# One modulation chunk of look-ahead in the state-space stage, and a weight reload one unit later

## The chip, the core and the metric

The kernel runs on one core of a Trainium2 chip. The metric is the device time in microseconds. A core has five engines with their own instruction streams: PE (TensorE, matrix products), DVE (VectorE), ACT (ScalarE), POOL (GpSimd) and SP (SyncE, which here only issues transfers). They are held together by semaphores that this kernel sets and waits for by hand.

## What is computed

One inference step of a two-layer decoder trunk for 256 prompt tokens and 8 x 8 sample tokens (320 together), model width 1024. Layer 0 mixes with an S5 state-space model, layer 1 with sparse attention; each is followed by a gated convolutional MLP. Scale, shift and gate of every sub-layer come from a modulation, which is a product of silu(c) with a weight matrix (w_mod). Of the reference the lines that matter here, cut:

```python
def adaln(c, w, b, n):
    return jnp.split(jax.nn.silu(c) @ w + b, n, axis=-1)      # the modulation
...
bu_re, bu_im = cmul(z_re, z_im, einsum(u, b_re), einsum(u, b_im))
acc_re, acc_im, s_re, s_im = lax.associative_scan(combine, (a_re, a_im, bu_re, bu_im), axis=1)
y = einsum(s_re, c_re) - einsum(s_im, c_im) + d_skip * h
...
# compressed keys and values of the paged cache: e = 0 keys, e = 1 values
blocks = rows[:, idx] + pe
hid = gelu(einsum('bnlkd,ldh->bnkh', blocks, w1) + b1)
out = einsum('bnkh,hd->bnkd', hid, w2)
```

## The kernel before

The state-space stage is a loop of 16 units that carries three jobs side by side. In the terms used below, unit u has

- **inputs(u)** on PE (line 654, 8 products): the input projection of two state tiles into four PSUM banks;
- **modulation** on PE (line 536, 16 products a chunk): one chunk of 2048 KB of the modulation weights, two chunks in units 5, 9 and 13 (the second one at the end of the unit);
- **hidden(u)** on PE (line 672, 32 products): the hidden layer of the compression for one of 8 samples, for keys in units 0 to 7 and for values in units 8 to 15, out of 8 cache pages of 128 KB and of the weights w1 (1024 KB, one set for keys, one for values, in the same buffer);
- **compressed(u-1)** on PE (lines 685 and 688), its second layer;
- **outputs(f)** on PE (line 702), in even units from 2 on, for f = u/2 - 1: the output projection of the units u-2 and u-1;
- the **scan of unit u** on DVE: it reads the four banks against a cosine and a sine table, scans (line 1751), and rotates back (lines 1471 and 1729; the last of these posts s_ready). After an even unit DVE also reads y of outputs(f) (line 1724), and after some units it turns a finished modulation block (line 1693);
- the **tables** on POOL (lines 1369 to 1376) for the unit after next to the one that has just finished: POOL's first instruction after a unit of DVE has finished is at line 1348 (last states), and it starts on the next tables right behind it.

PE runs these in the order inputs(u), modulation, hidden(u), compressed(u-1), outputs(f), second modulation, and then inputs(u+1). inputs(u+1) waits until DVE has read the banks of unit u; outputs(f) waits for s_ready of unit u-1; DVE's y read waits for outputs(f).

All loads of this stage are issued by one queue, SP's, strictly in program order: a wait of SP holds back everything behind it. The chunks of weights go through a ring of three slots (ring, 3 x 2048 KB). `chunk(name)` waits until the chunk three places earlier has been used by PE, and issues the load. The pages go to two buffers (XT), so those of unit u wait for hidden(u-2) (`hid_mm`, u - 1). Loading the second w1 waits for hidden(7) (`hid_mm`, 8). For units 0 to 7 SP issues the pages of unit u, then the chunk of unit u; for units 8 to 15 the chunk of unit u and then the pages of unit u. The second w1 stands between the chunk and the pages of unit 8.

Behind the stage come the gated output product (glu, lines 495 to 507), two MLPs, the attention and its products; all their loads wait for semaphores of the work before them.

Of the kernel before, what the change touches and what calls it, by code (L numbers as in the profile page):

```python
# [17 lines left out]
D, SEQ, DB, DS, PAST, PAGE = 1024, 256, 8, 8, 1024, 128  # L18
# [33 lines left out]
def build_step(nc, dram):  # L52
# [8 lines left out]
    with ctx:  # L61
        sems = {}

        def S(name):
            if name not in sems:
                sems[name] = ctx.enter_context(nc.semaphore(name))
            return sems[name]

        def sb(name, cols, dt=F32, rows=P):
            return ctx.enter_context(nc.sbuf_tensor(name, [rows, cols], dt))  # L70


        consts = sb("consts_sb", sum(n for _, n in CONST))
        vec = sb("vec_sb", sum(n for _, n in VEC))
        x_sb = sb("x_sb", KT * T)

# [38 lines left out]
        mod = sb("mod", 112 * NB)[:, :].rearrange("p (m b) -> p m b", b=NB)  # L115
# [168 lines left out]
        units = 2 * 8  # L284
        for j in range(NMOD0):
            add_chunk(f"mod{j}", whole(dram["w_mod"][j]), "mod_mm", j + 1)
        mod_of_unit = []
# [56 lines left out]
        for n, (_, loads, _, _) in enumerate(stream):  # L344
            slot_count[n % RING] += 16 * sum(pg is None or pg % 2 == 0 for _, _, pg in loads)
            odd_count[n % RING] += 16 * sum(pg is not None and pg % 2 == 1 for _, _, pg in loads)
            landed.append(slot_count[n % RING])
            odd_landed.append(odd_count[n % RING])
# [45 lines left out]
        def _(sp):  # L394
            def page(i):

                return sp.value_load(pages[0:1, i:i + 1], min_val=0, max_val=dram["pool_v"].shape[0] - 1)  # L397

            def chunk(name):
                n = place[name]  # L400
                _, loads, _, _ = stream[n]
                if n >= RING:
                    _, _, used_by, used_at = stream[n - RING]
                    sp.wait_ge(S(used_by), used_at)
                for dst, src, pg in loads:
                    d = dst(ring[:, n % RING, :])
                    if pg is None:
                        sp.dma_start(d, src).then_inc(S(f"ring{n % RING}"), 16)
                    elif pg % 2 == 0:
                        s = dram[src][page(pg)]  # L410
                        if src == "pool_k":
                            s = s.rearrange("p (e n) -> p e n", e=2)
                        sp.dma_start(d, s).then_inc(S(f"ring{n % RING}"), 16)
# [17 lines left out]
                chunk(stream[n][0])  # L431
            sp.dma_start(w1, dram["cmp_w1"][0].rearrange("p (l n) -> p l n", n=P)).then_inc(S("w1_in"), 16)
            sp.wait_ge(S("pages_in"), 16)
            for u in range(units):
                e, b = u // DB, u % DB
                if u >= DB:
                    for j in mod_of_unit[u]:
                        chunk(f"mod{j}")
                if u == DB:
                    sp.wait_ge(S("hid_mm"), DB)  # L440
                    sp.dma_start(w1, dram["cmp_w1"][1].rearrange("p (l n) -> p l n", n=P)).then_inc(S("w1_in"), 16)
                if u == 1:
                    sp.wait_ge(S("bt_mm"), 4)
                elif u >= 2:
                    sp.wait_ge(S("hid_mm"), u - 1)
                for j in range(NPG):
                    sp.dma_start(XT[u % 2][:, 256 * j:256 * j + 256],  # L447
                                 dram["pool_cmp"][e][page(NPG * b + j)]).then_inc(S(f"xt{u % 2}_in"), 16)
                if u < DB:
                    for j in mod_of_unit[u]:  # L450
                        chunk(f"mod{j}")
            for name in ("mod23", "mod24", "glu0", "glu1"):
                chunk(name)
# [1687 lines left out]
```

## Time and profile before

| | |
|---|---|
| median of 3 runs | 1158.04 us (1156.51 to 1159.6) |
| profiled execution | 1158.94 us, of which the span from first to last instruction 1157.1 us |
| mean granted TensorE clock | 0.943 |
| busy share PE / DVE / ACT / POOL | 89% / 70% / 48% / 23% |
| first and last instruction of the unit loop on PE | about 48.5 us and 278.6 us |

All times are in microseconds from the start of the span unless ns stands with them. A timeline row has the start, the duration, the engine, the line, what is written from what, and how many instructions are merged; a bracket at the end gives how long the engine had stood idle just before and what ended that. A row of waits has the total waited, how many times and the longest one.

### The profile page before, as it was taken

How to read it: one execution, taken by the hardware profiler on the slowest of the kernel's cores; microseconds unless marked ns; L12 is line 12 of the kernel's file. 1: busy time of each engine (PE TensorE's matmuls, PEld its weight loads, DVE VectorE, ACT ScalarE, POOL GpSimd, SP SyncE). 2: the span in 40 equal slices, each digit the busy share in tenths (PEclk: the TensorE clock that was granted, in tenths of full speed). 3: DMA queues.
4: the chain of work that ended last, by engine and by line, in shares of the span. 5: the costliest groups of instructions: out<-in, count | busy, mean ns of one | idle time of the engine just before them, and what ended most of it. 6: DMA issues, size and time to landing. Idle time of an engine off the chain costs nothing.

```text
span 1157.1 us, 19138 instructions
## 1 busy us (share of the span) xinstructions
PE 1031.7 (89%) x6852; PEld 727.2 (63%) x6852; DVE 813.5 (70%) x1278; ACT 554.3 (48%) x1129; POOL 262.0 (23%) x395
## 2 busy tenths in 40 slices
PE   3579979998979999999789987889989599999995
PEld 1245646664647777777557864546667377777774
DVE  6897896999578878844574568764645778878534
ACT  3211111221747666654463436854446477666542
POOL 4276665580002112100100122013400012112000
PEclk8789989998989999999889987889999799999998
DMA  8855868988624444344512520027882143443441
GB/s 354 336 200 181 310 237 342 329 297 339 266 79 146 146 146 161 127 157 157 190 74 80 196 92 19 1 84 249 270 305 104 65 146 146 146 146 114 159 143 45
DMA packets 52528, 205.01 MB, mean 177 GB/s; under 512 B 7250, under 2 KB 36050, under 8 KB 41810
## 3 DMA queue, kind: packets, MB, share of 16 engines
q1 hardware_dynamic: 49362, 195.40, 46.5%
q0 software_dynamic: 3072, 8.39, 2.3%
q8 instruction: 54, 0.88, 0.3%
q14 instruction: 40, 0.33, 0.1%
HBM read 199.39 MB, written 4.38 MB: 176 GB/s over the span
## 4 chain that ended last, share of the span: by engine, by line
PE 69%; DVE 17%; DMA 5%; SPq 4%; ACT 3%; issue 2%; DVEq 0%; ACTq 0%
PE PS L495 17%; PE PS L504 17%; PE PS L507 16%; DVE space L1471 6%; PE PS L912 4%; PE PS L672 4%; DVE wk_sb L1471 3%; DMA ring<-w_mod 2%; PE PS L547 2%; SPq L397 2%; DVE space L1751 2%; DVE rinv L1475 1%; SPq L447 1%; PE PS L844 1%; PE PS L536 1%
## 5 line engine op out<-in xcount | busy, mean ns | idle before, releaser
L504 PE MATMUL PS<-space_rounded,lo 128*128 128x320 bf16 x1344 | 389.3, 309 | 2.0 <-DVE lo L1471 2.0
L507 PE MATMUL PS<-space,ring 128*128 128x320 bf16 x1344 | 383.0, 300 | 0.0
L1471 DVE TENSOR_TENSOR lo<-ring,space_rounded 128x1024 bf16<-128x1024 f32 (+1 forms) x172 | 205.7, 1200 | 197.8 <-ACT space_rounded L1014 196.1
L495 PE MATMUL PS<-space_rounded 128*128 128x320 f32 x1344 | 294.3, 341 | 20.8 <-DVE space L1471 20.8
L1014 ACT ACTIVATE space_rounded<-ring 128x1024 fp32r<-128x1024 f32 (+1 forms) x172 | 176.8, 1033 | 206.5 <-PE PS L504 202.8
L495 PEld LDWEIGHTS PS<-space_rounded 128*128 128x128 f32 x1344 | 212.5, 190 | 41.9 <-DVE space L1471 25.4
L504 PEld LDWEIGHTS PS<-space_rounded,lo 128*128 128x128 bf16 x1344 | 130.0, 97 | 82.0 <-issue 3.3
L507 PEld LDWEIGHTS PS<-space,ring 128*128 128x128 bf16 x1344 | 132.5, 99 | 39.5
L672 PE MATMUL PS<-space 128*128 128x256 f32 (+1 forms) x512 | 118.0, 389 | 8.0 <-DMA space<-pool_cmp 8.0
L672 PEld LDWEIGHTS PS<-space 128*128 128x128 f32 x512 | 97.0, 192 | 37.7 <-issue 22.0
L1574 DVE SCALAR_TENSOR_TENSOR space<-space,vec_sb 128x336 f32<-128x336 f32 x176 | 91.7, 565 | 1.9 <-ACT space L1056 0.6
L1399 POOL COPY conv_state<-space 128x4 f32<-128x4 f32 x44 | 30.0, 681 | 268.0 <-ACT space L1048 268.0
L1106 ACT ACTIVATE space<-PS,cmp_bias 128x252 f32<-128x252 f32 x16 | 7.5, 471 | 144.7 <-PE PS L672 144.6
L1471 DVE TENSOR_TENSOR space<-space 128x256 f32<-128x256 f32 (+6 forms) x196 | 66.5, 358 | 11.9 <-ACT space L1079 6.2
L536 PE MATMUL PS<-ring,silc 128*32 128x512 f32 x416 | 56.6, 667 | 18.1 <-DMA ring<-w_mod 17.0
L1316 POOL DMA_DIRECT2D ring<-pool_k x32 | 23.0, 720 | 147.5 <-issue 147.5
L1056 ACT ACTIVATE space<-space,vec_sb 128x336 f32<-128x336 f32 x88 | 54.0, 660 | 1.5
L1751 DVE TENSOR_TENSOR_SCAN space<-space 128x1280 f32<-128x1280 f32 x16 | 52.7, 3295 | 0.6
L1236 ACT ACTIVATE space<-PS 128x512 f32<-128x512 f32 (+1 forms) x56 | 31.4, 589 | 40.9 <-PE PS L865 20.6
L547 PE MATMUL PS<-space,consts_sb 128*128 128x320 f32 x64 | 27.5, 597 | 24.7 <-ACT space L961 24.7
L912 PE MATMUL PS<-ring,space 128*128 128x256 f32 x192 | 46.0, 383 | 2.8 <-ACT space L1236 1.9
L1373 POOL TENSOR_TENSOR x_sb<-space 128x512 f32<-128x512 f32 x30 | 47.8, 1593 | 2.4
(230 smaller groups left out, 1356.7 us busy)
## 6 DMA issues: line engine op xcount, KB each, us to landing
ring<-w_mod SPq DMA_DIRECT2D x22, 2048.0 KB, 10.0
ring<-w_up SPq DMA_DIRECT2D x22, 2048.0 KB, 8.1
ring<-w_down SPq DMA_DIRECT2D x16, 1408.0 KB, 6.0
space<-pool_cmp SPq DMA_DIRECT2D x128, 128.0 KB, 3.0
ring<-w_mod_kv SPq DMA_DIRECT2D x4, 2048.0 KB, 11.3
ring<-w_kv SPq DMA_DIRECT2D x3, 2048.0 KB, 8.7
ring<-w_glu SPq DMA_DIRECT2D x2, 2048.0 KB, 8.1
space<-w_mod SPq DMA_DIRECT2D x2, 2048.0 KB, 13.8
```

What stands on the lines that cost most here:

```text
L495: pe.matmul(out, wr[:, p % SPLIT, at:at + P], src[0][:, k, :], start=start, stop=False)
L504: mm = pe.matmul(out, lo[:, p % SPLIT, at:at + P], src[1][:, k, :], start=False, stop=False)
L507: return pe.matmul(out, ring_hi[:, n % RING, P * tile:P * tile + P], src[2][:, k, :], start=False, stop=stop)
L536: mm = pe.matmul(PS[32 * g:32 * g + 32, 5, :], silc[:, 2 * (j % 4) + k, :], w[:, k, g, :], start=(j % 4 == 0 and k == 0), stop=(j % 4 == 3 ...
L547: mm = pe.matmul(PS[:, 7, 0:T], C["ones"], h[:, k, :], start=(k == 0), stop=(k == KT - 1))
L672: mm = pe.matmul(PS[:, 6, at:at + 32 * n], w1[:, l, :], pages_of[:, :, l % 8, :], start=(l == 0), stop=(l == 15), skip_group_check=True)
L912: mm = pe.matmul(PS[:, 7, 0:256], ops[c][0], ops[c][1], start=(c == 0), stop=(c == len(ops) - 1))
L1014: act.activation(wr[:, p % SPLIT, 0:P * tiles], ring[:, n % RING, c:c + P * tiles], ACT.Copy).then_inc(S("hi_ready"), 1)
L1056: act.activation(CV[:, s, a, :], e[:, a, 0:CW], ACT.Identity, bias=conv_b[:, l, m:m + 1], scale=conv_w[:, l, m, 0:1]).then_inc(S(f"conv0_{ ...
L1471: return dve.tensor_tensor(out, a, b, op)
L1574: post(dve.scalar_tensor_tensor(out=CV[:, s, a, :], in0=XE[:, s, a, k:k + CW], scalar=conv_w[:, l, m, k:k + 1], in1=CV[:, s, a, :], op0=AL ...
L1751: post(dve.tensor_tensor_scan(zf, decay, zf, 0.0, ALU.mult, ALU.add), "scanned")
```

## The change

In the loop of SP over the units the chunk of the next unit is issued behind the pages of this one, in all 16 units. The chunk of unit 0 moves ahead of the loop, and so ahead of the pages of unit 0. The load of the second w1 moves from unit 8 to unit 9: behind the pages of unit 8 and the two chunks of unit 9, ahead of the pages of unit 9. It still waits for hidden(7). The instructions of the other engines, the ring, the page buffers and what is transferred stay as they are.

```diff
             sp.wait_ge(S("pages_in"), 16)
+            for j in mod_of_unit[0]:
+                chunk(f"mod{j}")
             for u in range(units):
                 e, b = u // DB, u % DB
-                if u >= DB:
-                    for j in mod_of_unit[u]:
-                        chunk(f"mod{j}")
-                if u == DB:
+                if u == DB + 1:
                     sp.wait_ge(S("hid_mm"), DB)
                     sp.dma_start(w1, dram["cmp_w1"][1].rearrange("p (l n) -> p l n", n=P)).then_inc(S("w1_in"), 16)
                 if u == 1:
...
                 for j in range(NPG):
                     sp.dma_start(XT[u % 2][:, 256 * j:256 * j + 256],
                                  dram["pool_cmp"][e][page(NPG * b + j)]).then_inc(S(f"xt{u % 2}_in"), 16)
-                if u < DB:
-                    for j in mod_of_unit[u]:
+                if u + 1 < units:
+                    for j in mod_of_unit[u + 1]:
                         chunk(f"mod{j}")
             for name in ("mod23", "mod24", "glu0", "glu1"):
                 chunk(name)
```

## Rows read from the trace of the kernel before

**Rows 1.** The page's chain that ended last, by engine.
```profile
PE 69%; DVE 17%; DMA 5%; SPq 4%; ACT 3%; issue 2%; DVEq 0%; ACTq 0%
```
**Rows 2.** Waits of PE from 48.5 to 196: total, times, longest.
```profile
PE PS L536 <- DMA ring<-w_mod: 10.5, 3, 6.3
PE PS L672 <- DMA space<-pool_cmp: 8.0, 2, 7.7
```
**Rows 3.** Waits of PE from 196 to 272, all of them.
```profile
PE PS L536 <- ACT lo L1000: 1.0, 1, 1.0
```
**Rows 4.** Timeline of SP's issues (start, duration): unit 0, unit 2 and unit 8.
```profile
22.35 10.36 SPq L447 DMA_DIRECT2D space<-pool_cmp  x8
...
62.70 7.96 SPq L447 DMA_DIRECT2D space<-pool_cmp  x8
70.70 0.43 SPq L408 DMA_DIRECT2D ring<-w_mod  x1
...
158.62 0.33 SPq L441 DMA_DIRECT2D space<-cmp_w  x1
159.72 8.06 SPq L447 DMA_DIRECT2D space<-pool_cmp  x8
```
**Rows 5.** Timeline of PE: prologue, units 0, 2, 8, 9, 11 and 13.
```profile
25.76 3.64 PE L536 MATMUL PS<-ring,silc 128*32 128x512 f32 x16 [5.31 <-DMA ring<-w_mod]
...
53.94 8.03 PE L672 MATMUL PS<-space 128*128 128x288 f32 x32
...
80.18 3.64 PE L536 MATMUL PS<-ring,silc 128*32 128x512 f32 x16 [6.32 <-DMA ring<-w_mod]
...
169.80 9.44 PE L672 MATMUL PS<-space 128*128 128x288 f32 x32 [7.71 <-DMA space<-pool_cmp]
...
181.83 1.35 PE L654 MATMUL PS<-space 32*128 32x320 f32 x8
...
207.99 1.35 PE L654 MATMUL PS<-space 32*128 32x320 f32 x8
...
231.96 1.35 PE L654 MATMUL PS<-space 32*128 32x320 f32 x8
```
**Rows 6.** Waits of DVE from 48.5 to 276, the largest group.
```profile
DVE space L1724 <- PE PS L702: 13.9, 4, 7.2
```
**Rows 7.** Timeline of POOL: first instruction after DVE's units 1, 2, 9 to 13, 15.
```profile
75.92 0.46 POOL L1348 TENSOR_TENSOR space<-space 128x18 f32<-128x18 f32 x2 [3.13 <-DVE space L1729]
...
89.02 0.46 POOL L1348 TENSOR_TENSOR space<-conv_state,space 128x18 f32<-128x18 f32 x2 [1.65 <-DVE space L1729]
...
194.34 0.46 POOL L1348 TENSOR_TENSOR space<-wk_sb 128x18 f32<-128x18 f32 x2 [11.47 <-DVE wk_sb L1729]
...
208.29 0.46 POOL L1348 TENSOR_TENSOR space<-space 128x18 f32<-128x18 f32 x2 [6.00 <-DVE space L1729]
...
222.27 0.46 POOL L1348 TENSOR_TENSOR space<-conv_state,space 128x18 f32<-128x18 f32 x2 [6.00 <-DVE space L1729]
...
235.40 0.46 POOL L1348 TENSOR_TENSOR space<-wk_sb 128x18 f32<-128x18 f32 x2 [1.65 <-DVE wk_sb L1729]
...
248.97 0.46 POOL L1348 TENSOR_TENSOR space<-space 128x18 f32<-128x18 f32 x2 [3.24 <-DVE space L1729]
...
274.76 0.48 POOL L1348 TENSOR_TENSOR space<-wk_sb 128x18 f32<-128x18 f32 x2 [12.21 <-DVE wk_sb L1729]
```
**Rows 8.** Line 1751 from 48 to 276: ns min/median/max, first and last start.
```profile
L1751 DVE TENSOR_TENSOR_SCAN space<-space x16: 2824/3251/3923, 56.2 to 268.6; 128x1280 f32<-128x1280 f32 x16
```
**Rows 9.** Transfers issued from 22 to 33, median time from issue to landing.
```profile
space<-pool_cmp SPq DMA_DIRECT2D x8, 128.0 KB, 13.4
```
**Rows 10.** Transfers issued from 62 to 70.7.
```profile
space<-pool_cmp SPq DMA_DIRECT2D x8, 128.0 KB, 2.1
```
**Rows 11.** The transfer issued from 158 to 159.
```profile
space<-cmp_w SPq DMA_DIRECT2D x1, 1024.0 KB, 4.9
```
**Rows 12.** Chunks into the ring from 48.5 to 276, time to landing.
```profile
DMA to landing us min/median/max: 7.7/8.9/13.9
```

## The prediction

> **What bounds the kernel now.** I read the chain that ended last first. Over the whole span it lies mostly on PE [rows 1], but a share is an average over stages, so the stage itself has to be read. Asked for the stretch up to 340 us, the chain goes through the loop of units in two manners: up to 196 us it alternates between SP's page issues, a chunk's landing, a modulation and a hidden(u); from 196 to 276 us it is DVE alone, row behind row. The waits of PE say the same: up to 196 it stood 10.5 us for chunks and 8.0 us for pages [rows 2], and from 196 to 272 for no transfer at all [rows 3].
>
> The cycle of the first half can be read off SP and PE. hidden(0) starts at 53.94 and lasts 8.03 [rows 5]; SP then issues the pages of unit 2 at 62.70, which takes it 7.96 us, and only then the chunk of unit 2, at 70.70 [rows 4]. That chunk is used at 80.18, after PE stood idle for 6.32 us [rows 5]. So a chunk comes 18 us after the hidden layer that let its pages go, while the pages are needed later than the chunk. Units 4 and 6 repeat this with smaller waits. At unit 8 the second w1 is issued after hidden(7), at 158.62, then the pages, in 8.06 us [rows 4], and hidden(8) starts at 169.80 after 7.71 us of waiting [rows 5].
>
> **What removes these waits.** In units 9 to 15 the stream of SP already reads chunk, pages, chunk, pages, with the chunk of u+1 ahead of the pages of u+1, so behind those of u. After the change it is the same stream there, but for w1. The change gives the first eight units the order of the second eight, and the second eight show what then limits: no transfer [rows 3]. A page set lands 2.1 us after its issue [rows 10], so some 10.5 us after hidden(u-2); PE needs it one whole unit (12 us) and a modulation later. The ring holds: chunk u+1 needs the slot of u-2, which was used before the pages of u could go. With two chunks in a unit the slot comes free with the modulation of the unit under way, while SP is still issuing pages. No wait is added there.
>
> **What is late next: DVE, with POOL beside it.** PE's cost of a pair of units is 231.96 - 207.99 = 23.97 us [rows 5], without a second modulation. DVE's is read from POOL, whose instruction at line 1348 starts as soon as DVE has finished a unit [rows 7]. From one end to the next:
> - an even unit that starts right behind its predecessor: 89.02 - 75.92 = 13.10 in the first half, 235.40 - 222.27 = 13.13 in the second;
> - an odd unit after a y read: 248.97 - 235.40 = 13.57;
> - an odd unit after a turned modulation and a y read: 222.27 - 208.29 = 13.98;
> - the last pair, whose second unit has no tables beside it: 274.76 - 248.97 = 25.79.
>
> So a pair costs DVE 26.7 us and PE 24: DVE sets the pace when loads don't. These intervals hold a cost that a simple count of idle time misses. Unit 9 ran from the end of inputs(9), 181.83 + 1.35, to 194.34 [rows 5, 7]: 11.1 us, with POOL idle for 11.47 before its end. A unit that starts together with POOL's tables takes 13.1. POOL too: its work between two of its marker rows is 222.27 - 208.29 - 6.00 = 7.98 when DVE started late, and 235.40 - 222.27 - 1.65 = 11.48 when both started together [rows 7]. The scan alone goes from 2.82 to 3.92 us [rows 8]. A DVE that no longer waits meets POOL every time, and gives back part of what it gains.
>
> **The sum.** Unit 1 of DVE ends at 75.92, before the first removed wait, and I leave it there. From it, in us: units 2, 4, 6 and 10 at 13.10 are 52.40; unit 12 at 13.13; units 3, 7, 9 and 13 at 13.57 are 54.28; units 5 and 11 at 13.98 are 27.96; unit 8, after a turned modulation but no y read, 13.6 (between the last two kinds, nearest the first); the last pair 25.79. Together 187.2, so the last unit ends at 263.1 instead of 274.76: **11.7 us** gained.
>
> **The second w1.** This is the part that costs something. Its issue waits for hidden(7) as before, but now stands behind two chunks in SP's stream. PE without load waits goes from inputs(2), 72.5, over three pairs of 23.97 and one second modulation of 1.9 to inputs(8) at about 146.3, so hidden(7) ends near 146. hidden(6) ends 13 us earlier, near 133; pages(8) are issued until 141.5 and the two chunks of unit 9 at 141.5 and 142. A chunk behind another one lands up to 13.9 us after issue [rows 12], so the pair is in at about 156. w1 lands behind it: alone it took 4.9 us [rows 11], and streamed behind a full queue half of what a second chunk adds, (13.9 - 8.9) / 2 = 2.5. So w1 lands between 158.4 and 161, and PE, which wants hidden(8) near 150, stands for 8 to 11 us. Does DVE feel it? From the start of hidden(8) to that of inputs(9) it took 181.83 - 169.80 = 12.0, plus 1.35 for inputs(9) [rows 5]; the idle time before it is in that, as this hidden(8) took 9.44 against 8.03 of hidden(0), which followed work. So unit 9 of DVE starts at 158.4 + 13.5 = 171.9 at the earliest bound and 174.5 at the other. Without the stall it would start at 75.92 + 94 (units 2 to 8) + 0.6 = 170.5. The loss is 1.4 to 4.0; below that, nothing if the two chunks land faster. I take the lower, 1.4, since w1 comes behind a running queue, not into an empty one. Pages(9), queued on SP behind w1, are needed only after hidden(8), modulation and inputs. Net **10.3 us**.
>
> **The prologue.** The chunk of unit 0 now waits on SP for the use of the second chunk, whose modulation runs from 25.76 to 29.4 [rows 5], with the pages of unit 0 behind it. These start to issue at about 30 instead of 22.35, take 10.4 us [rows 4] and land some us later; at 13.4 us of landing time, as before in the full queue [rows 9], the last would come at 53.7, just before hidden(0) at 53.94. The queue drains over that time, so I take nothing here; the bounds are 0 and 3 us. The chunk itself comes earlier. All behind the stage waits on semaphores of the work before it, so it shifts as a block; I cost that at nothing, with 2 us either way for the granted clock of the later stages (the three runs span 3.1 us).
>
> Forecast: 1158.94 - 10.3 = 1148.6 for the profiled execution; the median lies 0.9 below that execution, so **1147.7 us**.
>
> **A rule weighed.** The rows show that DVE and POOL delay each other by 2.0 and 3.5 us in a unit [rows 7]. The Trainium skill, "SBUF — State Buffer", section "SBUF: two separate sides", says the two engines share a port pair that is an exclusive lock held for the whole instruction, so the loser blocks fully rather than sharing bandwidth. The rows agree that both lose; by the rule DVE could be the one to wait each time, which is rival 3.
>
> **Rivals.**
> 1. All of PE's waits for loads come back, 18.5 us [rows 2]: 1139.5. For it: DVE's idle time came from them, as its y reads waited 13.9 us for PE [rows 6]. Against: the 13.1 against 11.1 us units. Chance 0.08.
> 2. w1 lands much later than 161. Each us costs one; the end equals the present one when it lands at 169.8, the start of hidden(8) now, and the kernel is slower by over 0.3% past 173.3, 27 us after its issue. For it: two chunks and the pages of unit 8 stand before it. Against: no chunk in the loop needed over 13.9 us [rows 12]. At 168 the time would be 1156, at 175 it is 1163. Chance 0.03 on the slow side, 0.07 for a partial loss (1152.5 to 1157).
> 3. DVE pays the whole collision, POOL's extra 3.5 us instead of 2.0 in a unit: 1.5 us more in seven units of the first ten (2, 3, 4, 6, 7, 9, 10) is 10.5 us, so 1158. Against: five intervals of 13.1 to 13.6 at the present pace. Chance 0.03.
> 4. The order does nothing, because pages queued behind a chunk arrive late instead: 1158. Against: units 10 to 15 run that order with no load wait [rows 3]. Chance 0.05.
>
> **How the numbers follow.** The forecast has 0.74, with 1143 to 1152.5 as its own range (1.4 to 4.0 us for w1, 0 to 3 for the prologue, 2 for the clock). 0.3% is 3.5 us, about what can be told from no change here. Faster by more: forecast 0.74, rival 1 and most of the partial rival 2 (0.05): 0.87. Within: rivals 3 and 4 and the rest of 2: 0.10. Slower: 0.03. The range 1141 to 1153 leaves out rivals 3 and 4 and the tails.
>
> **What would show it.** In the changed kernel PE has no wait for w_mod between 62 and 158, POOL's marker rows at line 1348 stand 13.1 to 14.0 apart from unit 2 on, PE has one wait of 8 to 11 us at hidden(8), released by cmp_w, and the last marker stands at 263 to 267. Wrong: marker intervals near 11 (rival 1) or 14.6 (rival 3), waits of line 672 for pages (rival 4), hidden(0) later than 54, or a later stage that doesn't shift.

## The result and the profile after

The changed kernel takes 1147.15 us (median of 4 runs, 1145.46 to 1149.51) against 1157.62 us before (4 runs, 1156.51 to 1159.6): 10.5 us less, a ratio of 0.9908 (95% interval 0.9889 to 0.9927). The forecast was 1147.7, within 1141 to 1153. The profiled execution took 1146.74 us (1148.6 foretold), with a span of 1145.1. In its rows all lines behind SP's loop stand one number lower: line 1347 is line 1348 of before, 671 is 672, 653 is 654.

The chain that ended last, by engine, on the page after (against [rows 1]):

```profile
PE 71%; DVE 23%; ACT 3%; DMA 1%; issue 1%; SPq 0%; DVEq 0%; ACTq 0%
```

DMA and SP's queue, 9% of the chain before, are down to 1%, and DVE has their place. The 1% is the landing of the second w1, 12.65 us from 145.72 on: the chain still passes through that one load; what it costs is measured below. The waits of PE from 48.5 to 196 us after (total, times, longest), against [rows 2]:

```profile
PE PS L653 <- DVE space L1470: 11.8, 3, 9.2
PE PS L671 <- DMA space<-cmp_w: 6.2, 1, 6.2
```

No wait for a chunk (10.5 us before) or for pages (8.0 us) is left. The longest of the three waits on DVE, 9.2, is the start of the loop, which was there before (7.6); the other two are new, and mean that PE ran into its limit, being a unit ahead of DVE. The one load wait is the new one, for the second w1. DVE's own waits in the loop are for PE alone; it never waits for a table of POOL's.

The timeline of POOL after, the instruction at line 1347 that starts as soon as DVE has finished a unit (units 1 to 9, and 15), against [rows 7]:

```profile
75.62 0.46 POOL L1347 TENSOR_TENSOR space<-space 128x18 f32<-128x18 f32 x2 [3.13 <-DVE space L1728]
88.77 0.46 POOL L1347 TENSOR_TENSOR space<-conv_state,space 128x18 f32<-128x18 f32 x2 [1.65 <-DVE space L1728]
102.33 0.46 POOL L1347 TENSOR_TENSOR space<-wk_sb 128x18 f32<-128x18 f32 x2 [3.24 <-DVE wk_sb L1728]
115.47 0.46 POOL L1347 TENSOR_TENSOR space<-space 128x18 f32<-128x18 f32 x2 [1.65 <-DVE space L1728]
129.47 0.46 POOL L1347 TENSOR_TENSOR space<-conv_state,space 128x18 f32<-128x18 f32 x2 [6.00 <-DVE space L1728]
142.59 0.46 POOL L1347 TENSOR_TENSOR space<-wk_sb 128x18 f32<-128x18 f32 x2 [1.65 <-DVE wk_sb L1728]
156.17 0.46 POOL L1347 TENSOR_TENSOR space<-space 128x18 f32<-128x18 f32 x2 [3.24 <-DVE space L1728]
169.81 0.48 POOL L1347 TENSOR_TENSOR space<-conv_state,space 128x18 f32<-128x18 f32 x2 [3.24 <-DVE space L1728]
184.02 0.46 POOL L1347 TENSOR_TENSOR space<-wk_sb 128x18 f32<-128x18 f32 x2 [6.25 <-DVE wk_sb L1728]
...
264.14 0.47 POOL L1347 TENSOR_TENSOR space<-wk_sb 128x18 f32<-128x18 f32 x2 [12.20 <-DVE wk_sb L1728]
```

From unit 1 to unit 8 the ends stand 13.15, 13.56, 13.14, 14.00, 13.12, 13.58 and 13.64 us apart, the pace that the second half already had. The last unit ends at 264.14 instead of 274.76: 10.6 us earlier.

The second w1, in the issues of SP after (start, duration, how many):

```profile
133.55 8.10 SPq L446 DMA_DIRECT2D space<-pool_cmp  x8
141.99 0.81 SPq L408 DMA_DIRECT2D ring<-w_mod_kv  x2
145.72 0.33 SPq L440 DMA_DIRECT2D space<-cmp_w  x1
```

the time from issue to landing, for the second of the two chunks and for w1:

```profile
ring<-w_mod_kv SPq DMA_DIRECT2D x1, 2048.0 KB, 13.4
space<-cmp_w SPq DMA_DIRECT2D x1, 1024.0 KB, 12.6
```

and what PE makes of it (inputs(8), its modulation, hidden(8), inputs(9)), against the rows from 169.80 on in [rows 5]:

```profile
147.89 1.35 PE L653 MATMUL PS<-space 32*128 32x320 f32 x8 [1.83 <-DVE space L1470]
149.17 3.09 PE L535 MATMUL PS<-ring,silc 128*32 128x512 f32 x16
158.41 10.50 PE L671 MATMUL PS<-space 128*128 128x288 f32 x32 [6.16 <-DMA space<-cmp_w]
...
171.50 1.35 PE L653 MATMUL PS<-space 32*128 32x320 f32 x8
```

w1 took 12.6 us behind the two chunks, where it took 4.9 alone [rows 11]: the second chunk, issued at about 142.4, was in at about 155.8, and w1 2.5 us behind it. DVE noticed it by 1.99 us at the y read and 0.70 at the banks of unit 9 (timeline of DVE after):

```profile
171.72 0.55 DVE L1723 SCALAR_TENSOR_TENSOR space<-space,vec_sb,PS 128x320 f32<-128x320 f32 x1 [1.99 <-PE PS L701]
172.97 1.49 DVE L1470 TENSOR_TENSOR wk_sb<-PS,x_sb 128x1280 f32<-128x1280 f32 x1 [0.70 <-PE PS L653]
```

### The profile page after: what moved, and what is told of

It reads as the page before. It is cut to its first block, busy times and chain, and to the rows that moved or that the text cites. A ratio compares the mean times of both kernels' runs of the same rounds, so it can differ in the third digit from the quotient of the medians.

```text
span 1145.1 us, 19139 instructions
## 1 busy us (share of the span) xinstructions
PE 1029.7 (90%) x6852; PEld 724.9 (63%) x6852; DVE 817.6 (71%) x1278; ACT 555.1 (48%) x1129; POOL 271.2 (24%) x395
## 4 chain that ended last, share of the span: by engine, by line
PE 71%; DVE 23%; ACT 3%; DMA 1%; issue 1%; SPq 0%; DVEq 0%; ACTq 0%
PE PS L494 17%; PE PS L503 17%; PE PS L506 16%; DVE space L1470 7%; PE PS L911 4%; DVE wk_sb L1470 4%; PE PS L671 3%; DVE space L1750 3%; PE PS L843 2%; PE PS L546 2%; DVE rinv L1474 2%; DVE PS L1470 1%; PE PS L864 1%; PE PS L828 1%; PE PS L878 1%
## 5 line engine op out<-in xcount | busy, mean ns | idle before, releaser
L671 PEld LDWEIGHTS PS<-space 128*128 128x128 f32 x512 | 97.5, 193 | 36.2 <-issue 13.4
L1750 DVE TENSOR_TENSOR_SCAN space<-space 128x1280 f32<-128x1280 f32 x16 | 55.3, 3454 | 0.5
L1372 POOL TENSOR_TENSOR x_sb<-space 128x512 f32<-128x512 f32 x30 | 50.3, 1678 | 2.3
L1470 DVE TENSOR_TENSOR space<-PS,consts_sb 128x8 f32<-128x8 f32 (+5 forms) x69 | 27.2, 408 | 29.6 <-PE PS L735 17.1
```

Source lines behind the costliest of these rows:

```text
L671: mm = pe.matmul(PS[:, 6, at:at + 32 * n], w1[:, l, :], pages_of[:, :, l % 8, :], start=(l == 0), stop=(l == 15), skip_group_check=True)
L1372: tab(pool.tensor_tensor(tabl[:, :, 0:SEQ], pt1.rearrange("p (i t) -> p i t", i=2), pt2.rearrange("p (i t) -> p i t", i=2), op))
L1470: return dve.tensor_tensor(out, a, b, op)
L1750: post(dve.tensor_tensor_scan(zf, decay, zf, 0.0, ALU.mult, ALU.add), "scanned")
```

## The experiments

Theory A, from the prediction: the gain is the order of pages and chunks in the first eight units; after it DVE sets the pace, at units that are 2 us longer for POOL's tables beside them; the place of w1 and the prologue are worth next to nothing. The rivals stand with each run. Ratios are to the kernel before, run on the same chip as the variant.

### The changed kernel again

> The changed kernel once more, on the chip of the next three runs, as their yardstick: 1147 us (1145.5 to 1149.5), the last unit of DVE ending at 264 us. Both theories say the same here.

1147.53 us (6 runs), ratio 0.9912 (0.9891 to 0.9934), against 1156.97 before on this chip, so 9.4 us less. It is the yardstick for the next three. Its markers after units 1 and 15, and its hidden(8):

```profile
75.77 0.47 POOL L1347 TENSOR_TENSOR space<-space 128x18 f32<-128x18 f32 x2 [3.32 <-DVE space L1728]
...
263.18 0.46 POOL L1347 TENSOR_TENSOR space<-wk_sb 128x18 f32<-128x18 f32 x2 [12.22 <-DVE wk_sb L1728]
```

```profile
157.62 9.59 PE L671 MATMUL PS<-space 128*128 128x288 f32 x32 [6.36 <-DMA space<-cmp_w]
```

PE's wait for w1 is the same here, 6.4 us, but the modulation before it took 1.92 us and not 3.09, hidden(8) 9.59 and not 10.50, and from the end of unit 1 to that of the last unit DVE took 187.4 us, where it took 188.5 in the first profile.

### w1 back in its old place

```diff
-                if u == DB + 1:
+                if u == DB:
                     sp.wait_ge(S("hid_mm"), DB)
```

> The change, with the second w1 back in its old place ahead of the pages of unit 8. Theory A (the gain is the order of pages and chunks alone; the place of w1 is worth next to nothing): hidden(7) ends near 145.6, w1 is issued then and lands by 151, but the pages of unit 8 are issued from 146.8 to 155 and land at 157, so hidden(8) starts at 157 instead of 158.4; 1145.5 to 1147.5 us. Rival B (moving w1 is itself a part of the gain, because pages(8) no longer wait for hidden(7)): hidden(8) starts much later than 158.4, as the 11 us from hidden(7) to hidden(8) of the kernel before come back, and the time is 1150 or more.

1146.86 us, ratio 0.9905 (0.9884 to 0.9927): the same as the changed kernel. hidden(8), with PE's wait before it:

```profile
158.16 9.61 PE L671 MATMUL PS<-space 128*128 128x288 f32 x32 [6.09 <-DMA space<-pool_cmp]
```

The wait has changed its name and hardly anything else: w1 itself came in 5.0 us, but the pages queued behind it on SP came when w1 came before, 158.2 instead of 158.4 (157.6 in the second profile). Rival B falls; the move of w1 is no part of the gain.

### w1 ahead of the two chunks

```diff
-                if u == DB + 1:
-                    sp.wait_ge(S("hid_mm"), DB)
-                    sp.dma_start(w1, ...)
                 ...
                 for j in range(NPG):
                     sp.dma_start(XT[u % 2][...], dram["pool_cmp"][e][page(NPG * b + j)])...
+                if u == DB:
+                    sp.wait_ge(S("hid_mm"), DB)
+                    sp.dma_start(w1, ...)
                 if u + 1 < units:
```

> The change, with the second w1 issued behind the pages of unit 8 but ahead of the two chunks of unit 9. w1 is issued at 145.8 into an empty queue and lands near 150.7 (4.9 us as in the kernel before), so PE's wait of 6.2 us at hidden(8) falls to under 1 us. Theory A (DVE sets the pace and the wait of PE was nearly covered by its lead): inputs(9) no longer hold DVE back, unit 9 of DVE starts at 170.4 instead of 173.0, part of which the following units lose again to POOL; 1.2 to 2.6 us less than the changed kernel, about 1145.5. Rival B (PE sets the pace): all of the 6.2 us and the slow clock behind it come back, 8 us or more, 1139.

1145.82 us, ratio 0.9896 (0.9873 to 0.9919). hidden(8) and the markers after units 1 and 15:

```profile
152.28 8.03 PE L671 MATMUL PS<-space 128*128 128x288 f32 x32 [1.38 <-DMA space<-cmp_w]
```

```profile
75.45 0.46 POOL L1347 TENSOR_TENSOR space<-space 128x18 f32<-128x18 f32 x2 [3.13 <-DVE space L1728]
...
262.85 0.47 POOL L1347 TENSOR_TENSOR space<-wk_sb 128x18 f32<-128x18 f32 x2 [12.21 <-DVE wk_sb L1728]
```

PE gets back all but 1.4 us of its 6.2 (less than 1 was expected, and hidden(9) now waits 0.5 us for its pages), hidden(8) starts 6 us earlier and takes 2.5 us less, and the stage ends at 262.85 instead of 264.14 (or 263.18 in the second profile of the changed kernel). From the end of unit 1 on that is 187.4 us, against 188.5 (or 187.4). So PE is not the bound, and rival B (1139) falls. The interval overlaps that of the changed kernel: it is the lowest median of the versions that compute everything, but 1.7 us are not separated from none here.

### The same without POOL's tables

From unit 2 on the three operations that fill the cosine and sine tables are left out; their copies for the samples stay, and with them the semaphore that DVE waits for.

```diff
-                    pool.tensor_tensor(grid(pt1), fine(x1), coarse(x2), ALU.mult)...
-                    pool.tensor_tensor(grid(pt2), fine(y1), coarse(y2), ALU.mult)...
-                    ...
-                    tab(pool.tensor_tensor(tabl[:, :, 0:SEQ], ..., op))
+                    if u < 2:
+                        (the same)
```

> The kernel before this one, with POOL's work for the cosine and sine tables left out from unit 2 on (the three products and sums at the grid; the tables then hold other data). Nothing else changes, DVE executes the same instructions. Theory A (a unit of DVE costs 13.1 to 13.6 us only because POOL's tables run beside it, 11.1 without): DVE's units fall to about 11, PE with 24 us a pair becomes the bound, the last unit of DVE ends near 250 instead of 263, about 13 us less than with tables: 1133. Rival B (the units take 13 us for a reason of their own): no change against the kernel with tables.

1135.99 us, ratio 0.9814 (0.9787 to 0.984): 9.8 us less than with tables, 3 us short of the 13 expected. The markers after units 1, 2 and 15:

```profile
74.62 0.47 POOL L1347 TENSOR_TENSOR space<-space 128x18 f32<-128x18 f32 x2 [11.73 <-DVE space L1729]
85.62 0.46 POOL L1347 TENSOR_TENSOR space<-conv_state,space 128x18 f32<-128x18 f32 x2 [10.07 <-DVE space L1729]
...
250.19 0.46 POOL L1347 TENSOR_TENSOR space<-wk_sb 128x18 f32<-128x18 f32 x2 [12.66 <-DVE wk_sb L1729]
```

Unit 2 takes DVE 85.62 - 74.62 = 11.0 us instead of 13.1 with the same instructions, and the stage ends at 250.19, 12.7 us earlier. The scan from 48 to 276 (ns min/median/max) has lost its spread, against 2824/3588/3921 with tables:

```profile
L1751 DVE TENSOR_TENSOR_SCAN space<-space x16: 2824/2824/2826, 55.7 to 244.0; 128x1280 f32<-128x1280 f32 x16
```

All 16 now take what the fastest took in the kernel before with its proper tables [rows 8], so it isn't the other data in the tables that makes them fast. The chain from 48 to 280, by line, first with tables and then without (the view cuts the rows off at the end):

```profile
by line: DVE space L1470 27.2%; DVE space L1750 23.2%; DVE PS L1470 9.8%; DVE wk_sb L1470 9.1%; DVE conv_state L1470 7.2%; DVE space L1728 3.6%; PE PS L671 3.4%; issue 2.2%; DVE space L1723 1.9%; DVE wk_sb L1728 1.8%; PE PS L653 1.6%; DVE l
```

```profile
by line: PE PS L671 46.4%; PE PS L535 15.2%; PE PS L653 8.3%; PE PS L701 5.9%; DMA space<-pool_cmp 4.1%; PE PS L503 2.8%; PE PS L494 2.7%; PE PS L506 2.5%; PE PS L687 2.1%; issue 2.0%; SPq L397 1.5%; DVE space L1471 1.3%; SPq L443 1.3%; PE 
```

With tables the chain is DVE almost from end to end of the stage; without them it is PE. This is theory A: the bound behind the loads is DVE as slowed by POOL, and PE stands some 13 us behind it. Rival B falls.

### The kernel before, without POOL's tables

The same edit on the kernel before.

> The kernel before, with POOL's work for the cosine and sine tables left out from unit 2 on. Theory A (the collision of DVE and POOL is covered by the load waits in the first half, and by PE, which is as busy as DVE, in the second): inputs(10) on PE stays near 195, and the end comes at most 2 us earlier: 1156 to 1158.5. Rival B (the collision is a fixed price that every unit pays): DVE's units 2, 4, 6 and 11 to 14 are 2 us shorter and the end comes 10 us or more earlier, 1147.

1157.82 us against 1157.75, ratio 0.9997 (0.9983 to 1.0011): the same edit that is worth 9.8 us with the new order (and w1 ahead) is worth nothing in the total here. The largest wait of DVE from 48 to 276, against 13.9 in [rows 6]:

```profile
DVE space L1725 <- PE PS L702: 24.6, 5, 9.8
```

DVE's units are shorter, and it waits for PE that much longer. Of the 2.6 us by which the last unit ends earlier (272.19 against 274.76) little survives the next stage. Its first product and the load for the stage behind it, in the kernel before:

```profile
280.44 0.41 PE L495 MATMUL PS<-space_rounded 128*128 128x320 f32 x1
```

```profile
298.42 0.33 SPq L408 DMA_DIRECT2D ring<-w_up  x1
```

and without tables:

```profile
277.18 0.41 PE L495 MATMUL PS<-space_rounded 128*128 128x320 f32 x1
```

```profile
297.59 0.33 SPq L408 DMA_DIRECT2D ring<-w_up  x1
```

3.3 us at the first row have become 0.8 at the second. Between the two PE waits 3.9 us for DVE at line 504, where it waited 2.0 in the kernel before: PE comes earlier to a place where DVE holds it. That this is the whole reason was not tried.

### The move of w1 alone

```diff
-                if u == DB:
+                if u == DB + 1:
                     sp.wait_ge(S("hid_mm"), DB)
```

> The kernel before, with the second w1 alone moved to unit 9, behind the two chunks of unit 9. Theory A (no gain in it): pages(8) no longer wait for hidden(7), but w1 is issued at 158.6 behind two chunks issued near 155 and lands near 171 instead of 163.5, so hidden(8) starts at about 171 instead of 169.8: 1158 to 1160 us. Rival B (w1's place carries a part of the gain): hidden(8) starts at 164 or earlier, 1152 to 1154.

1158.34 us, ratio 1.0009 (0.9996 to 1.0022). hidden(8):

```profile
170.28 9.57 PE L672 MATMUL PS<-space 128*128 128x288 f32 x32 [8.11 <-DMA space<-cmp_w]
```

It starts at 170.28 instead of 169.80, again with w1 named where the pages were. w1 took 11.5 us behind the chunks here.

### The first chunk alone

```diff
             sp.wait_ge(S("pages_in"), 16)
+            for j in mod_of_unit[0]:
+                chunk(f"mod{j}")
             for u in range(units):
...
-                if u < DB:
+                if 0 < u < DB:
                     for j in mod_of_unit[u]:
```

> The kernel before, with the chunk of unit 0 alone moved ahead of the pages of unit 0. Theory A (the queue is full then anyway): hidden(0) starts at 54 as before, no change, 1157 to 1159 us. Rival B (the pages of unit 0 land too late): hidden(0) starts up to 3 us later and all with it, 1160 to 1161.

1159.56 us, ratio 1.0013 (0.9995 to 1.0031): no difference that can be told. hidden(0) starts at 54.28 instead of 53.94 [rows 5], without a wait for a load (54.05 with w1 alone moved, where the prologue is that of before):

```profile
54.28 8.19 PE L674 MATMUL PS<-space 128*128 128x288 f32 x32
```

## Why the prediction was right, point by point

**The removed waits.** Foretold: no wait for a chunk or a page in the first eight units. So it was, and neither of the two other parts of the diff carries any of the gain (w1 alone 1.0009, first chunk alone 1.0013; with w1 back in its place the gain is whole). From the end of unit 1 to that of the last the sum gave 187.2 us; the run whose stall at hidden(8) is nearly gone, w1 ahead of the chunks, took 262.85 - 75.45 = 187.4.

**DVE takes over, at POOL's price.** Foretold from the second half of the same trace: 13.10, 13.57, 13.10, 13.98, 13.10, 13.57, 13.6 us for units 2 to 8; measured 13.15, 13.56, 13.14, 14.00, 13.12, 13.58, 13.64. Of the units with tables beside them only unit 9, at 14.21 the one that w1 delayed, lies outside the 13.1 to 14.0 named as a sign. The median of the scan rose from 3251 to 3586 ns with it, since nearly every scan now meets POOL. The pair of experiments without tables shows that this price exists only where DVE sets the pace: 9.8 us of the total there, nothing of the total in the kernel before. (Its second half, where DVE set the pace too, did get shorter: 77.0 us from the end of unit 9 to that of the last unit, instead of 80.4.) Rival 1 (all 18.5 us of PE's waits come back) failed on it.

**The rule of the lock** (rival 3) was read as DVE paying the whole collision, 14.6 us in a unit. The ends are 13.1 to 13.6 apart, so it doesn't; both engines pay, DVE 13.1 us a unit with tables against 11.0 without. How they share it could be read off the trace of before, in unit 13: an operation of POOL, a scan of DVE that starts 0.02 us behind it, and POOL's copy after that.

```profile
241.70 1.27 POOL L1373 TENSOR_TENSOR x_sb<-space 128x512 f32<-128x512 f32 x1
241.72 3.92 DVE L1751 TENSOR_TENSOR_SCAN space<-space 128x1280 f32<-128x1280 f32 x1
243.03 2.70 POOL L1376 COPY x_sb<-x_sb 128x128 f32<-128x128 f32 x1
```

The scan takes 1.1 us more than its 2.82 alone, about what was left of POOL's operation; the copy, 0.29 us where no scan runs, ends at 245.73, just behind the scan's end at 245.64. Each waits in turn for one instruction of the other. The Trainium skill, "SBUF — State Buffer", section "SBUF: two separate sides", says that, for a DVE operation with two SBUF inputs beside a GpSimd operation that reads SBUF, whichever starts first has the shared port pair for its whole instruction and the other blocks fully. The trace agrees, by these three rows; it is rival 3's step from that to DVE losing each time that doesn't hold.

**w1.** Foretold to land between 158.4 and 161; hidden(8) started at 158.41 (157.62 in the second profile), at the early end. The way there was right: the pair of chunks in at about 156, w1 2.5 us behind it. So rival 2 (a much later landing) failed. PE's wait was mis-sized: 8 to 11 us foretold, 6.2 and 6.4 measured. The step left out that PE, by then a full unit ahead, waits at inputs(8) for DVE (1.83 us in both profiles); in the first the modulation before hidden(8) also took 3.09 us and not 1.9. Unit 9 of DVE started at 172.97 (171.9 to 174.5 foretold; the 13.5 us in that sum are 12.0 + 1.35 = 13.4, and were 14.6 here, as hidden(8) took 10.50).

What the stall cost DVE is seen best from the end of unit 1. With w1 ahead of the chunks unit 9 starts 170.18 - 75.45 = 94.7 us after it and the last unit ends 187.4 after it. In the first profile of the changed kernel unit 9 is 2.6 us later than that and the end 1.1; in the second 0.8 and nothing. So the term foretold at 1.4 (1.4 to 4.0) was worth 0 to 1.1 us: it was costed as a delay that stays, and it doesn't stay. A unit that starts late finds POOL's tables further on (POOL had 6.25 us of idle time after them) and is shorter. The collision that takes back part of a gain also takes back part of a delay. This is why bringing w1 earlier by 6 us moves the end of the stage so little.

**The prologue.** Costed at nothing, and hidden(0) waited for no load, though the pages of unit 0 were issued from 30.91 instead of 22.35. The prediction named a hidden(0) later than 54 as a sign of being wrong; it stands at 54.17. With the old prologue it stands at 54.05 in one profile (w1 alone moved) and 53.94 in the other, so 0.2 us tell nothing.

**The order did what it says** (against rival 4): in the changed kernel no page set came late, in either half.

**Behind the stage.** Costed as a plain shift, it isn't quite one. The last unit ends 10.6 us earlier, the first glu product 12.3, the next load of weights 9.4, the whole profiled execution 12.2. The two rows after:

```profile
268.13 0.41 PE L494 MATMUL PS<-space_rounded 128*128 128x320 f32 x1
```

```profile
288.98 0.33 SPq L408 DMA_DIRECT2D ring<-w_up  x1
```

Between the two the stretches differ in the granted clock (stretch, length, then busy time and instructions of PE, PEld, DVE, ACT and POOL, then the granted clock, DMA share and GB/s). Before:

```profile
285.00:288.60 3.60, 3.60 (x17) 2.29 (x15) 2.66 (x9) 0.00 (x0) 0.00 (x0) 0.55 1.03 435
288.60:293.00 4.40, 4.40 (x32) 2.96 (x31) 0.38 (x1) 1.55 (x2) 0.00 (x0) 0.98 0.98 375
```

After:

```profile
272.70:276.30 3.60, 2.77 (x11) 1.70 (x12) 3.20 (x7) 0.96 (x2) 0.00 (x0) 0.50 1.02 434
276.30:284.00 7.70, 7.70 (x45) 5.09 (x43) 1.66 (x5) 2.00 (x2) 0.00 (x0) 0.79 1.01 414
```

PE ran longer at the lower of its two levels (1.2 GHz) after a wait of 3.7 us for DVE, which in the profile before was 2.0. In the second profile of the changed kernel that wait is 2.0 again and the stretch from the first product to the load 18.0 us (18.0 before, 20.9 here), so this differs between executions of one kernel. Against the 10.6 us of the stage, the load and the whole execution lie 1.2 us below and 1.6 above, within the 2 us that the prediction allowed for later clocks. With so much play behind the stage, and gains of 10.5 and 9.4 us in the two sets of runs, it is partly luck that the median came within 0.6 us of the forecast; that the stage came out as summed is not.

## What to carry to other kernels

When one half of a loop stalls and the other half doesn't, read the second half first: its intervals already hold what the first will cost once it is fixed, collisions included, and a sum of idle times doesn't. A wait is worth what the next engine leaves of it; here 18.5 us of load waits on PE were worth about 10 us, because DVE, 2 us a unit slower beside POOL, was next. And a load moved behind two large transfers only changes the name of a wait if what it was exchanged for would have landed at the same time; follow both to their landing.

## What the runs showed of the hardware that was not expected

hidden(8) is the same 32 products in every version, and its time depends on what PE did before. Its stretches, first in the changed kernel (PE idle 6.16 us before it, after a slow modulation), then with w1 ahead of the chunks (1.38 us):

```profile
158.40:168.90 10.50, 10.49 (x34) 7.63 (x35) 10.26 (x8) 0.00 (x0) 7.88 (x7) 0.76 0.63 249
```

```profile
152.20:160.40 8.20, 8.12 (x35) 6.16 (x36) 7.96 (x8) 1.60 (x3) 4.82 (x8) 1.00 0.98 418
```

The granted clock is a mean of 0.76 in the one, so part at 1.2 and part at 2.4 GHz, and 1.00 in the other: 10.50 against 8.03 us. The stall alone is not the 2.5 us between them: in the six other profiles with 6.1 to 8.2 us of idle time before it, hidden(8) took 9.44 to 9.80 us, so 1.4 to 1.8 more than 8.03 (four of them are shown: 169.80 in [rows 5] and the rows at 157.62, 158.16 and 170.28 above). In the changed kernel's first profile the clock had fallen before the stall: the modulation from 149.17 on, behind the wait of 1.83 us, ran at a mean of 0.60 (1.00 in the second profile, behind the same wait). That DVE wins back most of a delay (2.6 us late at unit 9, 1.1 us at the end; 0.8 and nothing in the second profile), since POOL is further on by then, was not expected either.
